# Input and output projections in blocks of up to 512 columns, each multiplied in two halves of the contraction

## The edit

The input projection takes seven blocks that follow the parts: `CKV` with `KRP` (288 columns), the queries in two blocks of 384, and `QR`, `KR`, `VR` and the gate with 512 each. Each block comes as two chunks, one for each half of the contraction, so there are 14 chunks in place of 13, with at most 2048 elements to a partition, as before. A chunk of `w_ada` follows all but the first and the last. The output projection takes two blocks of 512 columns, each in two chunks (the last chunk of the second layer is cut in two again). The work on the queries is set anew among the chunks: `square_q` on ScalarE, and sums and scaling on VectorE by the chunk number `h`.

```diff
-IN_ORDER = [3, 4, 0, 1, 2, 5, 6, 7, 8, 9, 10, 11, 12]
-NB = len(IN_ORDER)
+IN_BLOCKS = ((CKV, QR), (Q, Q + 384), (Q + 384, CKV), (QR, KR), (KR, VR), (VR, GG), (GG, IN_COLS))
+NB = len(IN_BLOCKS)
+NC = 2 * NB
+OUT_PARTS = (((0, 0, 4), (0, 4, 4), (1, 0, 4), (1, 4, 4)), ((0, 0, 4), (0, 4, 4), (1, 0, 4), (1, 4, 2), (1, 6, 2)))
...
-        ada_extra = [0] + [1] * (NB - 1)
+        ada_extra = [0] + [1] * (NC - 2) + [0]
...
-            for p in range(NB):
-                c0 = IN_ORDER[p] * BLK
-                wd = min(BLK, IN_COLS - c0)
-                IN[l, p] = add("split", cols(w_in[l], c0, wd), DK * wd, wd, (proj_psum, NB * NT * l + NT * (p + 1)))
-                for _ in range(ada_extra[p]):
+            for c_ in range(NC):
+                p, hf = divmod(c_, 2)
+                c0, c1 = IN_BLOCKS[p]
+                IN[l, c_] = add("split", cols(w_in[l], c0, c1 - c0)[:, 4 * hf:4 * hf + 4, :], 4 * (c1 - c0), c1 - c0,
+                                (proj_psum, NB * NT * l + NT * (p + 1)) if hf else (in_half, NB * l + p + 1))
+                for _ in range(ada_extra[c_]):
...
-            for j in range(4):
-                OUT[l, j] = add("split", cols(w_out[l], BLK * j, BLK), SLOT, BLK, (out_psum, 12 * l + 3 * (j + 1)))
+            for j, (b, k0, nk) in enumerate(OUT_PARTS[l]):
+                ends = sum(q[1] + q[2] == DK for q in OUT_PARTS[l][:j + 1])
+                OUT[l, j] = add("split", cols(w_out[l], 512 * b, 512)[:, k0:k0 + nk, :], 512 * nk, 512,
+                                (out_psum, 6 * l + 3 * ends) if k0 + nk == DK else (out_part, 2 * l + j + 1 - ends))
...
-                        m["tmp"] = sb(f"outtmp{l}", [P, 2, BLK], f32, a)
+                        m["tmp"] = sb(f"outtmp{l}", [P, 2, 512], f32, a)
...
-                    for part, pos in ((QR, 7), (KR, 9)):
+                    for part, pos in ((QR, 4), (KR, 5)):
...
+                    def square_q(t):
+                        act.wait_ge(proj_made, NB * NT * l + NT * 3)
+                        act.wait_ge(tail_ss, l + 1)
+                        if t:
+                            act.wait_ge(qk_ss, 7 * l + t)
+                        s.activation(m["sq"], proj[:, t, Q:Q + HEADS * HD], ACT.Square).then_inc(q_sq, 1)
                     for p in range(NB):
-                        split_to(min(IN[l, p]["m"] + 2, UKV[l]["m"]))
-                        c0 = IN_ORDER[p] * BLK
-                        wd = min(BLK, IN_COLS - c0)
-                        for t in range(NT):
-                            act.wait_ge(proj_psum, NB * NT * l + NT * p + t + 1)
-                            s.activation(proj[:, t, c0:c0 + wd], psum[3 * (p % 2) + t][:, 0:wd], ACT.Copy).then_inc(proj_made, 1)
+                        split_to(min(IN[l, 2 * p]["m"] + 2, UKV[l]["m"]))
                         if p == 1:
-                            act.wait_ge(proj_made, NB * NT * l + NT * 2)
-                            for t in range(NT):
-                                if t:
-                                    act.wait_ge(ckv_ss, NT * l + t)
-                                s.activation(m["sq"][:, 0:LORA], proj[:, t, CKV:CKV + LORA], ACT.Square,
-                                             accum_out=stat[:, 8 + t:9 + t]).then_inc(ckv_ss, 1)
-                        if p == 2:
-                            act.wait_ge(dec_arg, l + 1)
-                            s.activation(sbflat[:, 0:1024], sbflat[:, 0:1024], ACT.Exp).then_inc(dec_exp, 1)
-                            s.activation(sbflat[:, 1024:2048], sbflat[:, 1024:2048], ACT.Exp).then_inc(dec_exp, 1)
-                            s.activation(dec[:], dec[:], ACT.Exp).then_inc(dec_exp, 1)
-                        if p == 2:
                             act.wait_ge(ckvc_loaded, 32 * (l + 1))
                             for kt in range(4):
...
                                 act.wait_ge(ckv_ss, NT * (l + 1))
                                 last = s.activation(m["sq"][:, ROPE * kt:ROPE * (kt + 1)], src, ACT.Square, accum_out=stat[:, 56 + kt:57 + kt])
                             last.then_inc(tail_ss, 1)
-                        if 5 <= p < 5 + NT:
-                            t = p - 5
-                            act.wait_ge(proj_made, NB * NT * l + NT * 5)
-                            act.wait_ge(tail_ss, l + 1)
-                            if t:
-                                act.wait_ge(qk_ss, 7 * l + t)
-                            s.activation(m["sq"], proj[:, t, Q:Q + HEADS * HD], ACT.Square).then_inc(q_sq, 1)
+                            act.wait_ge(dec_arg, l + 1)
+                            s.activation(sbflat[:, 0:1024], sbflat[:, 0:1024], ACT.Exp).then_inc(dec_exp, 1)
+                            s.activation(sbflat[:, 1024:2048], sbflat[:, 1024:2048], ACT.Exp).then_inc(dec_exp, 1)
+                            s.activation(dec[:], dec[:], ACT.Exp).then_inc(dec_exp, 1)
+                        if p == 3:
+                            square_q(0)
+                        if p == 4:
+                            square_q(2)
+                        split_to(min(IN[l, 2 * p + 1]["m"] + 2, UKV[l]["m"]))
+                        c0, c1 = IN_BLOCKS[p]
+                        for t in range(NT):
+                            act.wait_ge(proj_psum, NB * NT * l + NT * p + t + 1)
+                            s.activation(proj[:, t, c0:c1], psum[3 * (p % 2) + t][:, 0:c1 - c0], ACT.Copy).then_inc(proj_made, 1)
+                        if p == 0:
+                            act.wait_ge(proj_made, NB * NT * l + NT)
+                            for t in range(NT):
+                                if t:
+                                    act.wait_ge(ckv_ss, NT * l + t)
+                                s.activation(m["sq"][:, 0:LORA], proj[:, t, CKV:CKV + LORA], ACT.Square,
+                                             accum_out=stat[:, 8 + t:9 + t]).then_inc(ckv_ss, 1)
+                        if p == 3:
+                            square_q(1)
...
-                    for p in range(NB):
-                        split_to(min(IN[l, p]["m"] + 2, UKV[l]["m"]))
-                        if p == 3:
+                    for h in range(NC):
+                        split_to(min(IN[l, h]["m"] + 2, UKV[l]["m"]))
...
-                        if 6 <= p < 6 + NT:
-                            t = p - 6
+                        if 7 <= h < 7 + NT:
+                            t = h - 7
                             dve.wait_ge(q_sq, NT * l + t + 1)
                             v.tensor_reduce(pstat[:, 32 + 8 * t:40 + 8 * t], m["sq"].rearrange("p (h d) -> p h d", h=HEADS),
                                             axis=AX.X, op=ALU.add).then_inc(qk_ss, 1)
-                        if 8 <= p < 8 + NT:
-                            t = p - 8
+                        if 8 <= h < 8 + NT:
+                            t = h - 8
                             src = proj[:, t, Q:Q + HEADS * HD].rearrange("p (h d) -> p h d", h=HEADS)
                             dve.wait_ge(qk_rstd, 7 * l + t + 1)
                             link(v.tensor_tensor(src, src, pstat[:, 32 + 8 * t:40 + 8 * t].unsqueeze(2).to_broadcast([P, HEADS, HD]), ALU.mult))
                             v.tensor_tensor(src, src, wrow[:, LORA:LORA + HD].unsqueeze(1).to_broadcast([P, HEADS, HD]),
                                             ALU.mult).then_inc(qk_made, 1)
-                        if p == 9:
+                        if h == 10:
...
-                    for j in range(4):
+                    for j, (b, k0, nk) in enumerate(OUT_PARTS[l]):
                         split_to(OUT[l, j]["m"] + 2 if l == 0 else min(OUT[l, j]["m"] + 2, MM - 1))
+                        if k0 + nk < DK:
+                            continue
                         for t in range(NT):
-                            dve.wait_ge(out_psum, 12 * l + 3 * j + t + 1)
-                            cs = slice(BLK * j, BLK * (j + 1))
-                            n = 3 * j + t
+                            dve.wait_ge(out_psum, 6 * l + 3 * b + t + 1)
+                            cs = slice(512 * b, 512 * (b + 1))
+                            n = 3 * b + t
                             if n >= 2:
-                                dve.wait_ge(x1_made, 12 * l + n - 1)
-                            link(v.tensor_tensor(m["tmp"][:, n % 2, :], psum[3 * (j % 2) + t][:, 0:BLK], modg[:, KIND[t], cs], ALU.mult))
+                                dve.wait_ge(x1_made, 6 * l + n - 1)
+                            link(v.tensor_tensor(m["tmp"][:, n % 2, :], psum[n][:], modg[:, KIND[t], cs], ALU.mult))
                             v.tensor_tensor(x[:, t, cs], x[:, t, cs], m["tmp"][:, n % 2, :], ALU.add).then_inc(x1_made, 1)
...
-                    for p in range(NB):
-                        q = IN[l, p]
+                    for c_ in range(NC):
+                        p, hf = divmod(c_, 2)
+                        q = IN[l, c_]
                         wd = q["shape"]
```

(58 more changed lines are left out.)

## The program it belongs to

```python
IN_SIZES = (MLA_HEADS * QK_HEAD_DIM, KV_LORA_RANK, QK_ROPE_DIM,
            RET_HEADS * RET_DK, RET_HEADS * RET_DK, RET_HEADS * RET_DV, RET_WIDTH)   # 768, 256, 32, 512 x 4: 3104 columns
def mix_latent(h, ckv_ctx, krope_ctx, state_ctx, w_in, kv_norm, w_ukv, q_norm, k_norm, decay_logit, w_out):
    ...
    q, ckv, krope, qr, kr, vr, g = split_in_proj(h @ w_in)                           # h has 1024 columns
    q = rope_tail(rmsnorm(q.reshape(B, T, MLA_HEADS, QK_HEAD_DIM), q_norm), cos_m, sin_m)
    ckv = rmsnorm(ckv, kv_norm)
    k_lat, v_lat = mla_kv(ckv, krope, w_ukv, k_norm)
    ...
    a = block_attention(q, k, v).reshape(B, T, MLA_WIDTH)
    qr = apply_rope(qr.reshape(B, T, RET_HEADS, RET_DK), cos_r, sin_r)
    kr = apply_rope(kr.reshape(B, T, RET_HEADS, RET_DK), cos_r, sin_r) * (RET_DK ** -0.5)
    ...
    r, _, _ = bidir_retention(qr, kr, vr, decay_logit, state_ctx[:, 0], state_ctx[:, 1])
    return jnp.concatenate([a, retention_output(r, g)], axis=-1) @ w_out
```

## The kernel as it stood

| What | Value |
|---|---|
| Time, median of 3 runs | 1440.15 us (1439.19 to 1443.85) |
| Profiled execution, first to last instruction | 1436.6 us |
| TensorE matmul busy in it | 1329.9 us (93%) |
| VectorE busy | 865.3 us (60%) |
| ScalarE busy | 650.3 us (45%) |
| GpSimd busy | 166.6 us (12%) |
| Mean granted clock of TensorE, of full speed | 0.960 |
| Read from HBM | 295.13 MB |

### One profiled run, no edit

How to read it: one execution, slowest core, us unless ns; L and a number is a source line. 1 busy time by engine, 2 the same in 40 slices (tenths; PEclk the granted TensorE clock), 3 DMA queues, 4 the chain that set the end, 5 groups by cost and what they waited for, 6 DMA issues and landing times.

```text
span 1436.6 us, 22468 instructions
## 1 busy us (share of the span) xinstructions
PE 1329.9 (93%) x8868; PEld 1184.2 (82%) x8869; DVE 865.3 (60%) x969; ACT 650.3 (45%) x838; POOL 166.6 (12%) x266
## 2 busy tenths in 40 slices
PE   5899978988999999979998897899999999999996
PEld 1788955787999999878986686699899999999894
DVE  0623455664242433552345667688888898888887
ACT  2342224432232323224322543467767767777662
POOL 1121642111000000012163202000000000000000
PEclk8999999998999999989988998799999999999998
DMA  9566454754343342516645142599989989899891
GB/s 349 174 223 212 174 207 142 219 180 141 138 135 129 109 153 89 175 48 217 223 162 198 45 132 89 182 302 332 308 291 346 293 290 351 290 304 332 300 306 73
DMA packets 201759, 300.28 MB, mean 209 GB/s; under 512 B 7984, under 2 KB 174096, under 8 KB 195552
## 3 DMA queue, kind: packets, MB, share of 16 engines
q1 hardware_dynamic: 195424, 279.15, 58.5%
q0 software_dynamic: 6272, 20.23, 4.8%
HBM read 295.13 MB, written 4.23 MB: 208 GB/s over the span
## 4 chain that ended last, share of the span: by engine, by line
PE 72%; DVE 10%; DMA 6%; ACT 5%; POOL 4%; issue 3%; POOLq 0%; ACTq 0%; SPq 0%; DVEq 0%
PE bank L1621 11%; PE bank L1623 10%; PE bank L1622 10%; PE bank L779 9%; PE bank L645 6%; PE bank L628 4%; PE bank L630 4%; PE bank L629 4%; DMA raw<-in_w_in 3%; PE bank L1634 2%; DVE wlo L1291 2%; PE bank L698 2%; PE bank L1782 2%; ACT whi L357 2%; DMA raw<-in_w_ada 2%
## 5 line engine op out<-in xcount | busy, mean ns | idle before, releaser
L1621 PE MATMUL bank<-whi,xeh 128*128 128x256 f32 x792 | 225.3, 284 | 2.9 <-DVE xel L518 1.5
L1623 PE MATMUL bank<-whi,xel 128*128 128x256 f32 x792 | 223.9, 283 | 0.0
L1622 PE MATMUL bank<-wlo,xeh 128*128 128x256 f32 x792 | 223.7, 283 | 0.0
L362 DVE TENSOR_TENSOR wlo<-rawx,whi 128x2048 fp32r<-128x2048 f32 (+1 forms) x81 | 174.5, 2170 | 50.3 <-ACT whi L357 50.3
L1291 DVE TENSOR_TENSOR wlo<-raw,whi 128x2048 fp32r<-128x2048 f32 (+1 forms) x39 | 86.9, 2227 | 168.2 <-ACT whi L1079 168.1
L1621 PE MATMUL bank<-whi,hTh 128*128 128x256 f32 (+1 forms) x624 | 180.6, 289 | 5.4 <-DVE wlo L1291 3.2
L362 DVE TENSOR_TENSOR wlo<-raw,whi 128x2048 fp32r<-128x2048 f32 (+1 forms) x81 | 165.5, 2052 | 24.3 <-ACT whi L357 23.3
L1623 PE MATMUL bank<-whi,hTl 128*128 128x256 f32 (+1 forms) x624 | 178.0, 285 | 0.0
L1622 PE MATMUL bank<-wlo,hTh 128*128 128x256 f32 (+1 forms) x624 | 177.8, 285 | 0.0
L1621 PEld LDWEIGHTS bank<-whi,xeh 128*128 128x128 f32 x792 | 151.4, 191 | 6.5 <-issue 3.0
L357 ACT ACTIVATE whi<-rawx 128x2048 fp32r<-128x2048 f32 (+1 forms) x81 | 145.4, 1813 | 19.0 <-PE bank L779 17.4
(11 more groups left out here) (290 smaller groups left out, 2543.7 us busy)
## 6 DMA issues: line engine op xcount, KB each, us to landing
raw<-in_w_ada SPq DMA_DIRECT2D x48, 1024.0 KB, 7.3
raw<-in_w_exp_gate SPq DMA_DIRECT2D x36, 1024.0 KB, 7.0
rawx<-in_w_exp_up SPq DMA_DIRECT2D x27, 1024.0 KB, 8.3
rawx<-in_w_exp_down SPq DMA_DIRECT2D x27, 1024.0 KB, 5.0
raw<-in_w_in SPq DMA_DIRECT2D x24, 1024.0 KB, 5.5
raw<-in_w_exp_up SPq DMA_DIRECT2D x18, 1024.0 KB, 7.2
raw<-in_w_ffn_gate SPq DMA_DIRECT2D x11, 1024.0 KB, 5.4
raw<-in_w_ffn_up SPq DMA_DIRECT2D x11, 1024.0 KB, 6.3
```

The costliest lines, as they stand in the source:

```text
L362: v.tensor_tensor(wlo[:, k % RING, 0:z], mraw(k % MRING)[:, 0:z], whi[:, k % RING, 0:z].bitcast(f32), ALU.subtract).then_inc(lo_made, 1)
L1621: mm(out, ah, bh, start=first, stop=False)
L1622: mm(out, ah, bl, start=False, stop=False)
L1623: return mm(out, al, bh, start=False, stop=last)
```

## A guess before measuring

The prediction took GpSimd's turning of KR, started by the query scaling, to bound the input projection's end; 2 x (8.5 - 1 + 1), put at 17 to 18 us, off 1440.15 us gave 1422 us, range 1410 to 1433 us.

## Timing with the edit

Run time went down by 0.85%.

| What | Before | After |
|---|---|---|
| Time, median | 1439.67 us (1437.39 to 1443.85, 4 runs) | 1427.46 us (1425.3 to 1433.31, 4 runs) |
| Ratio after to before | | 0.9915 (95% interval 0.9889 to 0.9942) |
| Profiled execution, first to last instruction | 1436.6 us | 1427.3 us |
| TensorE matmul instructions, busy | 8868, 1329.9 us | 7716, 1307.1 us |

A forecast was written before the change was run, and what follows sets the result against it.

The forecast's parts named there:

- The main cause: End of input projection: TensorE waits for GpSimd's KR rotary terms, so earlier query scaling ends the stage 8 to 9 us earlier.
- One link of the forecast: Old kernel, input projection: GpSimd turns the second query tile at 164.48 us once scaled, with 24.2 us of work behind it.
- When the query tile is scaled: Input projection: scaling of the second query tile moves to behind chunk 12's split, at 154 to 156 us.
- round trip: Input projection: load, split halves, block and next w_ada chunk, two blocks to a trip, about 10 us a block.
- the first block (`CKV` with `KRP`): Start of input projection: the 288-column block ends at about 63 us, against 67.5 us for 512 columns before.
- a chunk of 36 matmuls of 512 columns: Input projection: 36 matmuls in place of 72 take 8.2 us, so 9.8 us a chunk.
- The same in the second layer: Layer 1's input projection: the stage ends 8 to 9 us earlier, as in the first layer.
- What the overlap gives back: Behind the query scaling: more splits overlap GpSimd's work, giving back about 1 us in each layer.
- The output projection: Output projection: two halves of 8.2 us replace blocks of about 8.6 us, with a wider end copy; about 1 us less each.

## Review

### Why the prediction was right, and where it was off

**The main cause, as forecast.** The stage behind the input projection starts when GpSimd has turned the last tile of `KR`, and GpSimd starts on its long run when VectorE has scaled the latent query tiles. The change brings that scaling forward. With the scaling alone put one chunk later in the changed kernel, nothing is left of the gain (1442.16 us against 1440.98 us before); with the scaling alone one block earlier in the old kernel, 8.1 us of the 12.2 us are there (1432.85 us against 1440.98 us). The other 4 us need TensorE's earlier end as well: in the old kernel with the early scaling no wait for GpSimd was left, and TensorE ended last. Even with GpSimd's turning of `QR` and `KR` left out altogether, the old kernel gained only 9.8 us by the medians (1431.2 us). One link of the forecast was read too simply: it took the second latent query tile to start GpSimd in the old kernel too, but there that tile was scaled by 163.4 us and had to wait until 164.48 us for GpSimd to be through with the first one.

**When the query tile is scaled: right in layer 0.** The prediction laid the chunks out by their round trip (load, both halves of the split, matmuls, next `w_ada` chunk) and had the tile scaled at 154 to 156 us; it was at 154.2 us. That was in part luck: the first block (`CKV` with `KRP`) ended 3.5 us earlier than forecast (59.5 in place of 63 us), and the nine chunks behind it took 2.3 us more in all (59.55 to 140.47 us). The last five of these were put at 9.8 us each and took 10.0 us. One term in that was off: a chunk of 36 matmuls of 512 columns was put at 8.2 us and took 8.56 us, as these lines of the chain of waits of the changed kernel show (a `w_ada` chunk ends at 122.34 us, the next begins at 130.90 us).

```profile
59.55 1.04 PE bank L1647 x8
...
121.35 0.99 PE bank L1647 x8
122.34 0.43 PE bank L1634
130.90 0.99 PE bank L1647 x8
...
140.47 1.04 PE bank L1647 x8
```

The 8.2 us came from the dense stage, where 36 such matmuls follow each other at 0.228 us. Here they follow at 0.232 us, and the first one behind a `w_ada` chunk takes 0.43 us. The old 256-wide block took 8.74 us, so the double width itself gave 0.2 us a chunk. Where TensorE did not wait, chunks followed at 9.55 us (121.35 to 130.90 us).

**"The same in the second layer": the step that failed.** From the first matmul of the projection to GpSimd's start on that tile, layer 0 went from 117.2 to 107.8 us, but layer 1 only from 116.9 to 111.6 us. There the load of the first 512-wide chunk (the first half of `QR`) took 6.6 us, where the 384-wide chunk ahead of it had given TensorE 6.5 us of matmuls. The chain of waits of the changed kernel:

```profile
649.95 1.04 PE bank L1647 x8
651.01 6.60 DMA raw<-in_w_in
657.64 1.92 ACT whi L1084
659.65 2.30 DVE wlo L1302
661.99 0.79 PE bank L1634
```

TensorE stood 3.2 us for it (1.7 us was the longest such wait in layer 0), and behind the wait ran at the lower clock for a while. This is no chance of one execution: in the two other profiles with the new blocks (the scaling one chunk later; the turning left out) the same load of layer 1 took 6.28 and 6.32 us and TensorE stood 2.9 and 2.7 us, while in layer 0 this load took 5.07 to 5.13 us in all three. Why it takes longer in layer 1 stays open. The view by stretch (us, busy us of PE, PEld, DVE, ACT and POOL, granted clock, DMA share, GB/s):

```profile
642.40:673.40 31.00, 27.55 (x137) 21.84 (x140) 10.08 (x13) 10.28 (x13) 4.56 (x19) 0.89 0.57 200
673.40:702.40 29.00, 28.77 (x136) 20.59 (x140) 6.95 (x4) 8.78 (x8) 1.87 (x2) 1.00 0.60 218
```

The granted clock of 0.89 over the first stretch holds 14 matmuls at about 0.43 us each, half the rate of the 0.23 us later on; over them alone, from 661.9 to 668.1 us, it is 0.51, the lower of its two levels (1.2 GHz). The same dip (0.89) stood at the same place with the turning left out. The prediction took two layers for one: ahead of GpSimd's run layer 1 gained 5.3 us, where layer 0 gained 9.4 us. The whole stage of layer 1 gained 2.3 us in place of the 7.5 us forecast, that of layer 0 6.2 us.

**What the overlap gives back: mis-sized.** The prediction had about 1 us a layer for VectorE's splits that now fall into GpSimd's run. GpSimd's run grew by 3.2 us in layer 0 (24.2 to 27.4 us) and 3.0 us in layer 1 (25.9 to 28.9 us); of the 9.4 and 5.3 us gained ahead of it that leaves 6.2 and 2.3 us. The changed kernel's GpSimd timeline in layer 1, with two of its operations and then the same two later on:

```profile
730.20 3.22 POOL L961 TENSOR_TENSOR proj<-htok 128x512 f32<-128x512 f32 x1
733.50 3.23 POOL L955 TENSOR_TENSOR htok<-proj,const 128x512 f32<-128x512 f32 x1
738.48 1.29 POOL L961 TENSOR_TENSOR proj<-htok 128x512 f32<-128x512 f32 x1
739.85 1.28 POOL L955 TENSOR_TENSOR htok<-proj,const 128x512 f32<-128x512 f32 x1
```

VectorE's timeline of the same stretch of the changed kernel:

```profile
729.79 2.48 DVE L1302 TENSOR_TENSOR wlo<-raw,whi 128x2048 fp32r<-128x2048 f32 x1 [4.94 <-ACT whi L1084]
733.04 2.52 DVE L1302 TENSOR_TENSOR wlo<-raw,whi 128x2048 fp32r<-128x2048 f32 x1 [0.78 <-ACT whi L1084]
```

Each split of 2048 elements that runs into GpSimd's work costs it 1.9 us (3.22 against 1.29, 3.23 against 1.28). In both layers the old kernel had one such split behind its second query tile, since its last chunk was only 32 columns wide; now there are two, which is 2 us of the 3. The third falls beside VectorE's product of the keys with their decay, which now runs into GpSimd's work too (four small GpSimd operations take 2.59 us beside it, 1.72 us without):

```profile
741.76 1.61 DVE L1453 TENSOR_TENSOR kd<-proj,dec 128x512 f32<-128x512 f32 x2 [6.19 <-ACTq L1070]
```

The Trainium skill, page "SBUF — State Buffer", section "Who interferes with whom", states that a VectorE instruction with two SBUF inputs contends with a GpSimd instruction that reads SBUF, and that such contention is an exclusive lock; by that rule each split holds GpSimd up until it ends, and the trace agrees: the operation that began at 730.20 us came 1.9 us late, and the split beside it ended at 732.27 us, 2.1 us after that start.

**The output projection: mis-sized.** The prediction had 1 us less in each layer. Put alone into the kernel before, it gave nothing (1442.29 us against 1440.18 us, ratio 1.0013, 0.9997 to 1.0028). Its matmuls did take 1.1 us less in layer 0 there, but TensorE's wait for VectorE behind them was 0.5 us longer. In the profiles before and after the whole change its layer-0 stretch from first matmul to the mixer's first one went from 48.95 to 48.69 us, and that of layer 1 up to the router's first matmul from 49.98 to 49.80 us.

**What was not seen.** Layer 1's first two chunks are split by VectorE ahead of the residual of layer 0's last block, and they are now 1152 elements in place of 2048. VectorE's timeline before:

```profile
600.66 2.29 DVE L1291 TENSOR_TENSOR wlo<-raw,whi 128x2048 fp32r<-128x2048 f32 x1
603.25 2.29 DVE L1291 TENSOR_TENSOR wlo<-raw,whi 128x2048 fp32r<-128x2048 f32 x1 [0.30 <-ACT whi L1079]
605.46 0.69 DVE L1374 TENSOR_TENSOR ftmp<-bank,modg 128x512 f32<-128x512 f32 x1
```

and after:

```profile
594.24 1.36 DVE L1302 TENSOR_TENSOR wlo<-raw,whi 128x1152 fp32r<-128x1152 f32 x1
596.08 1.36 DVE L1302 TENSOR_TENSOR wlo<-raw,whi 128x1152 fp32r<-128x1152 f32 x1 [0.48 <-ACT whi L1084]
597.61 0.69 DVE L1385 TENSOR_TENSOR ftmp<-bank,modg 128x512 f32<-128x512 f32 x1 [0.17 <-PE bank L650]
```

From the start of the first split to the residual it is 4.8 us before and 3.4 us after: 1.4 us that no term of the forecast had.

**The sum of one profile of each.** Start of layer 0: 0.8 us less (in four profiles with the old first blocks its first matmul came at 47.3 to 49.0 us, in three with the new ones at 44.4 to 46.5 us); its stage 6.2 us; on to layer 1's first matmul 1.3 us; its stage 2.3 us; on to the router 0.1 us; the expert part 1.4 us more, where nothing was changed. Together 9.3 us, the difference of the spans; the medians differ by 12.2 us. The forecast of 18 us had the cause, and counted layer 1 too high; its own terms, in each layer 8.5 us for the scaling less 1 us given back, and 1 us for the output projection, add up to 17 us.

**What TensorE gained and GpSimd kept.** TensorE's own end in the stage came 9.3 us earlier in layer 0 (134.1 to 124.8 us from its first matmul) and 5.4 us in layer 1 (134.4 to 129.0 us); the block of 32 columns, which is gone, had taken 11.3 us in layer 0. GpSimd's end came 6.2 and 2.3 us earlier, and it ends last. With the turning left out of both kernels they lie 22.2 us apart (1431.2 and 1408.96 us), so some 10 us of TensorE's gain were lost on a wait for GpSimd.

### What to carry to other kernels

When a stage is nearly full on one engine, look for the work that starts late in it and runs on behind it on another: moving VectorE's scaling of three tiles by one block was worth 8 us here, where halving the matmul instructions of the output projection was worth nothing. A narrow remainder can cost TensorE as much as a full block (11.3 us against 8.7 us here, with the clock at its lower level for 6.8 us of it), so cut blocks to the parts and leave none. What one layer's trace shows isn't yet the other's: a load that nearly fitted behind the matmuls ahead of it in one layer (5.1 us) took 6.3 to 6.6 us in the next.

### What the runs showed of the hardware

- A matmul of 32 columns, with a weight load of its own, came 0.112 us after the one before (168.01, 168.12, 168.23 us) at the granted clock of 1.00, one of 256 columns 0.119 us, one of 512 columns 0.23 to 0.24 us. So from 32 to 256 columns the spacing grew by 0.007 us, and from 256 to 512 by 0.11 us. The Trainium skill, page "TensorE: Matmul & The Clock Gate", section "LDWEIGHTS (loading the stationary operand)", puts a weight load at its columns divided by 1.2 in ns, by which an estimate for 128 columns is 107 ns; the spacing of 112 ns in the trace agrees. That the weight load sets the pace there is a reading: no run changed it by itself.
- In the middle of the block of 32 columns, after 4.6 us of such matmuls (at 172.47 us), the spacing went to 0.213 us, about half the rate, with no idle time ahead of it. The granted clock was 1.00 from 166.7 to 172.4 us and 0.51 from there to 179.2 us, the lower of its two levels (1.2 GHz). 72 of these matmuls took 11.3 us.
- The matmuls of the output projection, half as many of double width, took 33.7 us in place of 34.8 us on TensorE (layer 0, with the output projection alone changed).
- The load of the first half of `QR`, 1 MB as in the other layer, took 6.3 to 6.6 us in layer 1 and 5.1 us in layer 0, in three profiles with the new blocks; no run shows why.
